# First layer's modulation summed in two halves of k-tiles, with part of the sums on TensorE

## The edit

The head is done in two halves of two k-tiles. A slab now holds 256 columns of shift and 256 of scale of the same two k-tiles, so that four slabs give one half of phase 0's modulation. In each of the first half's slabs VectorE sums two of the four k-tiles and TensorE the other two, as matmuls of the weights by a column of cond; in the second half's, VectorE sums four, four, four and two. The first two column blocks of phase 0 each run their first chunk when the first half is ready (both chunks come in one slab, pair_block), and their second chunk when the second half is. The row scaling moves from ScalarE to VectorE, in column blocks. c and the identity have their own small loads ahead, the rest of the constants is loaded later by ScalarE's queue, and SyncE issues the first slabs before it waits for the cleared buffers. The sums of phase 1's modulation stand one block later. The rest of the diff, not shown, is semaphores, counts, and two waits for the constants.

```diff
@@ -101,8 +101,14 @@
...
 
-ADA_HEAD = 8
 PHASES, PHASE_W, PHASE_A = 4, 12, 8
+HALVES, HALF_A = 2, 4
+ADA_HEAD = HALVES * HALF_A
+
+
+BY_VECTOR = ((2, 2, 2, 2), (4, 4, 4, 2))
+
+PARTS = ((0, 5), (32, 2))
 FIRST = PHASES * PHASE_W
 MIXED, HEADS_W = 128, 137
 
@@ -317,11 +329,19 @@
...
-            sp.wait_ge(set_up, 2)
-            sp.dma_start(cst[:, :], d["constants"]).then_inc(small_landed, 16)
+            sp.dma_start(stage[0:KT, 0, 0:P], d["c"].rearrange("a (r q) -> (a r) q", q=P)).then_inc(c_landed, 16)
+            w = d["sgu_w_in"][0]
+            ada0, ada1 = d["ada_w"][0], d["ada_w"][1]
+
+            def half_sums(h, a):
+
+                part = lambda m: lambda s: s.rearrange("p (k m n) -> p k m n", k=4, m=2)[:, :, m, :]
+                load(sp, n, (part(0), kslab(ada0, a, h * S, S), LAND - 16), (part(1), kslab(ada0, a, D + h * S, S), 16))
+
+            for a in range(3):
+                half_sums(0, a)
...
@@ -331,19 +351,36 @@
...
+            sp.wait_ge(set_up, 2)
             for place, source in small:
                 sp.dma_start(place, source).then_inc(small_landed, 16)
-
-            w = d["sgu_w_in"][0]
-            ada0, ada1 = d["ada_w"][0], d["ada_w"][1]
-            for a in range(8):
-                load(sp, n, (whole(), kslab(ada0, a % 4, a // 4 * 4 * NB), LAND))
+            half_sums(0, 3)
+
+            def pair_block(h):
+
+                sp.wait_ge(ada_read, 1 if h == 0 else 4)
+                block_of = lambda e: lambda s: s[:, e * CW:(e + 1) * CW].rearrange("p (k n) -> p k n", k=2)
+                load(sp, n, (block_of(0), kslab(w, h, W2, NB, 2), LAND - 16), (block_of(1), kslab(w, h, W2 + NB, NB, 2), 16))
+
+            def phase_ada(p, a):
+
+                col = p + 1 + a // 4 * 4 if p < 3 else 8 + a // 4
+                if (p, a) == (0, 1):
+                    sp.wait_ge(ada_read, 5)
+                load(sp, n, (whole(), kslab(ada0, a % 4, col * NB), LAND))
+
+            pair_block(0)
+            for a in range(HALF_A):
+                sp.wait_ge(ada_read, min(a + 2, 4))
+                half_sums(1, a)
+            pair_block(1)
+            phase_ada(0, 0)
...
-                for j in range(PHASE_W):
+                for j in range(HALVES if p == 0 else 0, PHASE_W):
                     load(sp, n, (whole(), kslab(w, p, W2 + j * NB if j < 8 else (j - 8) * NB), LAND))
-                    if j < PHASE_A:
-                        col = p + 1 + j // 4 * 4 if p < 3 else 8 + j // 4
-                        load(sp, n, (whole(), kslab(ada0, j % 4, col * NB), LAND))
+                    a = j - 1 if p == 0 else j
+                    if a < PHASE_A:
+                        phase_ada(p, a)
...
@@ -608,25 +645,39 @@
...
+            act.dma_start(cst[:, C_ID:C_ID + P], d["constants"][:, C_ID:C_ID + P]).then_inc(ident_landed, 16)
             for t in range(T):
-                act.dma_start(x[:, t, :], d["x"][0, t * P:(t + 1) * P, :]).then_inc(x_landed, 16)
-            act.wait_ge(vec_kept, 1)
-            nc.scalar.activation(cond[:, :], va[:, A_C:A_C + KT], ACT.Silu).then_inc(cond_ready, 1)
-            act.wait_ge(x_landed, 32)
-            act_squares(act, n, lambda t: x[:, t, :])
+                act.dma_start(x[:, t, :], d["x"][0, t * P:(t + 1) * P, :]).then_inc(x_tile[t], 16)
+            act.wait_ge(c_turned, 1)
+            nc.scalar.activation(cond[:, :], ps[:, 7, P // 2:P // 2 + KT], ACT.Silu).then_inc(cond_ready, 1)
+            for t in range(T):
+                act.wait_ge(x_tile[t], 16)
+                if t:
+                    act.wait_ge(n_ss, t)
+                nc.scalar.activation(junk, x[:, t, :], ACT.Square, accum_out=ss[:, t:t + 1]).then_inc(n_ss, 1)
+            n.sq.base += 2
             act_root(act, n)
-            act.wait_ge(n_rstd, n.nrm.base)
-            for t in range(T):
-                nc.scalar.activation(y[:, t, :], x[:, t, :], ACT.Copy, scale=rstd[:, t:t + 1]).then_inc(n_out, 1)
-            for g in range(8):
+
...
+            def half_modulated(h):
+
+                act.wait_ge(scales, h + 1)
+                act.wait_ge(xt_kept, h + 1)
+                for k in range(2 * h, 2 * h + 2):
+                    ins = nc.scalar.activation(tf[:, h, k % 2 * S:(k % 2 + 1) * S], xt[:, k, :], ACT.Identity,
+                                               bias=mod[:, 0, k:k + 1], scale=hscale[:, k:k + 1])
+                ins.then_inc(t_kept, 1)
+                act_split(act, n, 1, a_hi[:, 2 * h:2 * h + 2, :], modulated=True, fresh=True)
...
@@ -650,16 +701,23 @@
...
+            turned_kept(0)
+            turned_kept(1)
             hi_next(act, n, 0)
-            modulated(0)
-            for k in range(1, AHEAD):
-                hi_next(act, n, k)
+            half_modulated(0)
+            turned_kept(2)
+            hi_next(act, n, 1)
+            for g in range(3, 8):
+                turned_kept(g)
+            hi_next(act, n, 2)
+            half_modulated(1)
             for p in range(PHASES):
                 for j in range(PHASE_W):
-                    act_steps(act, n, 2)
+                    act_steps(act, n, (3, 1)[j] if p == 0 and j < HALVES else 2)
...
-                    if p < 3 and j == 9:
+                        act.dma_start(cst[:, C_TRI:C_END], d["constants"][:, C_TRI:C_END]).then_inc(cst_landed, 16)
+                    if p < 3 and j == (10 if p == 0 else 9):
...
@@ -1244,25 +1302,78 @@
...
+            def half_sum(h, a):
+
+                k = n.raw.base % RAWS
+                dve.wait_ge(landed[k], LAND * (n.raw.base // RAWS + 1))
+                kts = BY_VECTOR[h][a]
+                for j in range(kts):
+                    w, c = raw[:, k, j * NB:(j + 1) * NB], cond[:, 4 * a + j:4 * a + j + 1]
+                    if a == j == 0:
+                        if h:
+                            dve.wait_ge(ada_acc, h)
+                        ins = nc.vector.tensor_scalar(ps[:, 6, :], w, c, None, ALU.mult)
+                    else:
+                        dve.wait_ge(dv_step, n.dv.at())
+                        done = a == HALF_A - 1 and j == kts - 1
+                        ins = nc.vector.scalar_tensor_tensor(out=(acc, acc_s)[h][:, :] if done else ps[:, 6, :], in0=w, scalar=c, in1=ps[:, 6, :],
+                                                             op0=ALU.mult, op1=ALU.add)
+                    if a == HALF_A - 1 and j == kts - 1:
+                        ins.then_inc(ada_acc, 1)
+                        n.sums.base += 1
+                    else:
+                        ins.then_inc(dv_step, 1)
+                        n.dv.base += 1
+                raw_done(dve, n)
+
+            def half_modulated(h):
+
+                pair = lambda a: a.rearrange("p (m k) -> p m k", m=2)[:, :, 2 * h:2 * h + 2]
+                dve.wait_ge(ada_summed, h + 1)
+                at, parts = PARTS[h]
+                then(dve, n, nc.vector.tensor_reduce(agg[:, :], ps[:, 7, at:at + 4 * parts].rearrange("p (a q) -> p q a", q=4), AX, ALU.add))
+                nc.vector.tensor_tensor(pair(mod[:, 0, 0:32]), agg[:, :].rearrange("p (m k) -> p m k", m=2),
+                                        pair(vb[:, B_ADA:B_ADA + 32]), ALU.add).then_inc(ada_kept, 1)
+                n.ada.base += 1
+                dve.wait_ge(ada_kept, 1 + n.ada.base)
+                k2 = slice(2 * h, 2 * h + 2)
+                nc.vector.scalar_tensor_tensor(out=hscale[:, k2], in0=mod[:, 0, 16 + 2 * h:18 + 2 * h], scalar=1.0,
+                                               in1=va[:, A_PRE + 2 * h:A_PRE + 2 * h + 2], op0=ALU.add, op1=ALU.mult).then_inc(scales, 1)
...
+            def half_split(h):
+
+                n.kept.base += 1
+                dve.wait_ge(t_hi, h + 1)
+                nc.vector.tensor_tensor(a_lo[:, 2 * h:2 * h + 2, :], tf[:, h, :].rearrange("p (k s) -> p k s", k=2),
+                                        a_hi[:, 2 * h:2 * h + 2, :].bitcast(F32), ALU.subtract).then_inc(t_lo, 1)
+                n.tg.base += 1
...
             dve.wait_ge(cond_ready, 1)
-            early = (ps[:, 6, :], ps[:, 5, :])
-            ada_sum(dve, n, 0, acc, early)
+            half_sum(0, 0)
+            half_sum(0, 1)
             n.sq.base += 2
             dve.wait_ge(n_ss, n.sq.base)
-            nc.vector.tensor_scalar(var[:, :], ss[:, :], 1.0 / D, EPS, ALU.mult, ALU.add).then_inc(n_var, 1)
-            ada_sum(dve, n, 1, acc, early)
-            dve.wait_ge(n_sd, n.nrm.base + 1)
-            nc.vector.reciprocal(rstd[:, :], sd[:, :]).then_inc(n_rstd, 1)
-            n.nrm.base += 1
-            ada_sum(dve, n, 2, acc, early)
-            ada_sum(dve, n, 3, acc, early)
-            for a in range(3):
-                ada_sum(dve, n, a, acc_s, early)
-            ada_keep(dve, n, 0, 0)
-            ada_sum(dve, n, 3, acc_s, early)
+            dve_root(dve, n, D)
+            normal_block(0)
+            half_sum(0, 2)
+            normal_block(1)
+            dve.wait_ge(vec_turned, 1)
```

(168 more changed lines are left out.)

## The program it belongs to

```python
cond = jax.nn.silu(c)
for i in range(DEPTH):
    mod = cond @ ada_w[i] + ada_b[i]          # 2048 -> 3 x 2048
    shift, scale, gate = jnp.split(mod, 3, axis=-1)
    h = rms_norm(x, pre_g[i]) * (1 + scale[:, None, :]) + shift[:, None, :]
    if i % N_MIXERS == 0:
        y = sgu_mixer(h, sgu_w_in[j], ...)    # begins with h @ w_in, 2048 -> 3 x 4096
...
```

## The kernel as it stood

| what | value |
|---|---|
| time, median of 3 runs | 2589.05 us (2586.72 to 2590.45) |
| span of the profiled execution | 2587.7 us |
| PE busy | 2523.5 us, 98% of the span |
| DVE busy | 1635.7 us, 63% |
| ACT busy | 1358.7 us, 53% |
| chain that ended last | PE 92%, DVE 4%, issue 2%, ACT 2%, DMA 0% |
| mean granted TensorE clock | 0.991 |

### Its profile

How to read it: one execution, slowest core, us unless ns; L and a number is a source line. 1 busy time by engine, 2 the same in 40 slices (tenths; PEclk the granted TensorE clock), 3 DMA queues, 4 the chain that set the end, 5 groups by cost and what they waited for, 6 DMA issues and landing times.

```text
span 2587.7 us, 33489 instructions
## 1 busy us (share of the span) xinstructions
PE 2523.5 (98%) x11958; PEld 2085.6 (81%) x11958; DVE 1635.7 (63%) x2516; ACT 1358.7 (53%) x1918; POOL 413.8 (16%) x288
## 2 busy tenths in 40 slices
PE   4999999999998999998999999999999999999999
PEld 3788788888887888887887788788888888888887
DVE  7779987767677677766655554555545545545544
ACT  4555664444447455555476666654544444444443
POOL 0155462111020000010000000034100011110111
PEclk8999999999999999999999999999999999999999
DMA  9989877778785766654545454555565555565554
GB/s 350 314 276 340 293 250 256 270 278 285 254 290 155 217 208 199 201 179 153 183 152 173 152 163 148 177 176 182 180 195 186 188 195 184 190 195 180 184 189 147
DMA packets 363831, 549.06 MB, mean 212 GB/s; under 512 B 32332, under 2 KB 126128, under 8 KB 363312
## 3 DMA queue, kind: packets, MB, share of 16 engines
q1 hardware_dynamic: 361872, 541.24, 63.3%
q10 hardware_dynamic: 1824, 6.04, 0.6%
HBM read 545.13 MB, written 2.10 MB: 211 GB/s over the span
## 4 chain that ended last, share of the span: by engine, by line
PE 92%; DVE 4%; issue 2%; ACT 2%; DMA 0%; SPq 0%; POOL 0%; ACTq 0%; DVEq 0%; POOLq 0%
PE ps L1943 54%; PE ps L1948 27%; PE ps L1928 1%; PE ps L1930 1%; PE ps L1929 1%; DVE ps L1050 1%; PE ps L2019 1%; DVE lo L1021 1%; PE ps L1968 1%; PE ps L2249 1%; PE ps L2248 1%; ACT hi L437 1%; PE ps L2123 1%; PE ps L2036 0%; PE ps L2040 0%
## 5 line engine op out<-in xcount | busy, mean ns | idle before, releaser
L1021 DVE TENSOR_TENSOR lo<-raw,hi 128x1024 fp32r<-128x1024 f32 x838 | 1083.6, 1304 | 747.5 <-ACT hi L437 746.7
L437 ACT ACTIVATE hi<-raw 128x1024 fp32r<-128x1024 f32 x838 | 881.2, 1058 | 763.7 <-PE ps L1948 677.0
L1943 PE MATMUL ps<-hi,a_hi 128*128 128x512 f32 (+1 forms) x2144 | 852.9, 398 | 6.8 <-issue 4.7
L1943 PE MATMUL ps<-hi,a_lo 128*128 128x512 f32 (+1 forms) x2144 | 838.1, 391 | 0.0
L1948 PE MATMUL ps<-lo,a_hi 128*128 128x512 f32 (+1 forms) x2144 | 575.2, 390 | 0.6 <-DVE lo L1021 0.6
L1943 PEld LDWEIGHTS ps<-hi,a_hi 128*128 128x128 f32 x2144 | 404.6, 189 | 95.5 <-issue 11.6
L1948 PEld LDWEIGHTS ps<-lo,a_hi 128*128 128x128 f32 x2144 | 403.4, 188 | 86.3 <-DVE lo L1021 1.5
L1943 PEld LDWEIGHTS ps<-hi,a_lo 128*128 128x128 f32 x2144 | 404.6, 189 | 79.6
L1943 PE MATMUL ps<-hi,b_hi 128*128 128x512 f32 x1024 | 404.1, 395 | 0.3 <-ACT y L769 0.3
L1943 PE MATMUL ps<-hi,b_lo 128*128 128x512 f32 x1024 | 399.3, 390 | 0.0
L1948 PE MATMUL ps<-lo,b_hi 128*128 128x512 f32 x1024 | 274.3, 390 | 0.0
(11 more groups left out here) (290 smaller groups left out, 1904.3 us busy)
## 6 DMA issues: line engine op xcount, KB each, us to landing
raw<-in_ada_w SPq DMA_DIRECT2D x96, 1024.0 KB
raw<-in_sgu_w_in SPq DMA_DIRECT2D x96, 1024.0 KB
raw<-in_w_up SPq DMA_DIRECT2D x64, 1024.0 KB
raw<-in_w_down SPq DMA_DIRECT2D x64, 1024.0 KB
raw<-in_w_in SPq DMA_DIRECT2D x42, 1024.0 KB
raw<-in_sgu_w_out SPq DMA_DIRECT2D x32, 1024.0 KB
raw<-in_w_in SPq DMA_DIRECT2D x128, 256.0 KB
raw<-in_mla_w_in SPq DMA_DIRECT2D x33, 512.0 KB
```

The lines of the kernel that those rows point to most:

```text
L437: nc.scalar.activation(hi[:, q % CHUNKS, :], raw[:, r % RAWS, q % 2 * CW:(q % 2 + 1) * CW], ACT.Copy).then_inc(hi_ready, 1)
L1021: nc.vector.tensor_tensor(lo[:, q % CHUNKS, :], raw[:, r % RAWS, q % 2 * CW:(q % 2 + 1) * CW], hi[:, q % CHUNKS, :].bitcast(F32), ALU.subt ...
L1943: nc.tensor.matmul(ps[:, 2 * s + t, 0:width], x[:, k0 + j, t * P:(t + 1) * P], hi[:, c, w], start=begins, stop=False)
```

## Measured

The edit hardly moved the run time (+0.32%).

The kernel after the change took 2595.41 us (median of 6 runs, 2593.34 to 2598.59) against 2587.99 us before (6 runs, 2586.72 to 2590.45): 1.0032 times as long, 95% interval 1.0021 to 1.0043, or 7.4 us more. The profiled execution took 2598.59 us, 3.2 us above its median, and its span is 2596.8 us against 2587.7.

What follows compares the result with a forecast made beforehand. TensorE, saturated after the head, was taken as the bound; two early chunks of 2.72 us, with the full phase still near 44 us, save about 5.5 of 2589 us, giving 2583.5 us, range 2577 to 2588.

Steps and rivals of the forecast that it cites:

- the start of the full phase: End of the head, all four k-tiles ready: put at about 44 us, no earlier than the 43.49 before.
- the two chunks done early: Head of phase 0: two chunks at 2.72 us each run before the rest is ready, taking 5.4 us out of later work.
- The first half: Head, first two k-tiles: four slabs at about 1.4 us of VectorE each, first matmul at about 27 us.
- The second half: Head, last two k-tiles: fourteen of sixteen on VectorE at 0.69, 9.6 us, from about 30 to near 40 us.
- reduction, scaling and split: Head, behind the last sums: 7.3 us as before, less about 3 us because TensorE sums the columns.
- The slower clock at the restart: TensorE restarting for the full phase: the slower clock may be paid again; no size given.
- Modulation one block later at the border: Phase borders: with VectorE's longer in-order queue, could start the full phase 9 us later, 2592 us; slower by over 0.2%: 0.07.

## Review

### Why the prediction was wrong

It said that the change would save about 5.5 us; it cost 7.4. The step that failed is the start of the full phase, the point from which TensorE has all four k-tiles of its input and works on without waiting for the head: it was put at 44 us, about where it had been (43.49), and came at 50.50. That is the main cause of the outcome: it ate what the two chunks done early had won, so the head gave nothing back. The rest of the loss comes from two small moves in the same change: the rest of the constants loaded from ScalarE's queue behind the spatial weights, which the prediction did not mention, and phase 1's modulation one block later. In the profiled execution TensorE stood 0.66 us behind the kernel before once the head was done, 4.94 after the first of the two, and 7.72 after the second. With both undone (the sums for phase 1 still one block later) and the halved head kept, the kernel took 2591.36 us beside a before of 2588.50, 2.9 us more (0.05% to 0.24%), not 7.4 (0.21% to 0.43%). By these medians some 8.4 of the 12.9 us between forecast and result lie with the head and some 4.5 with the two moves; the two intervals just meet, so the shares are rough.

- **The two chunks done early.** Right: they ran, 5.4 us of later work at full clock. Even by its own figures the forecast should have taken off the half microsecond from 43.49 to 44. But the full phase started at 50.50, and this term, mis-sized by 6.5 us, ate the gain: the second half's sums began 5.0 us late and took 1.6 us longer. What stands behind them (reduction, scaling and split) was put at 4.3 us and took 4.3.
- **The first half.** The first chunk was put at 27 us and came at 32.37. The prediction priced VectorE's half of the sums (1.4 us a slab; measured 1.5) and put TensorE's half at nothing. A slab's two k-tiles are sixteen pairs of weight load and matmul on TensorE and took 3.43 us there, where sixteen such pairs took 1.84 us at 41.87. VectorE took 1.5 us for its two. So the half that was handed over was the longer one, by more than double at this pace. TensorE ran from 11.8 to 29.2 us without a pause while VectorE stood idle 4.7 and 3.0 us for it. By the prediction's sum, work given back to VectorE should cost time. With the constants' load out of the way, and three k-tiles of four on VectorE in place of two, the first chunk came at 30.07 in place of 32.05, the full phase at 48.75 in place of 50.56, and TensorE's lag was 2.0 us lower, though the run time did not resolve it (2593.48 against 2594.17 us). So TensorE's sums hold some 2 of the 5 us; what holds the rest was not taken apart.
- **The second half.** Put at 30 to 40 us, it ran from 35.0 to 46.2. It began late by the five microseconds of the first half, and each multiply-add took 0.78 us, not 0.69. In the code they now form one chain, each waiting for the one before, where two chains alternated; that this is the cause was not tried by itself.
- **The slower clock at the restart.** It was said that it may be paid again, and it was: between 46 and 60 us the granted clock is 0.76, and the first chunk of the full phase took 4.51 us (50.50 to 55.01), not the 2.72 of a chunk at full clock. But the kernel before pays it as well: its first chunk took 5.25 us (43.49 to 48.74), at a granted clock of 0.77 between 40 and 60 us. So it is no part of the loss.
- **The constants' load.** The prediction did not mention it. Issued behind the spatial weights it held ScalarE for 4.66 us, with the evictions and the rounding behind it; TensorE stopped for 2.43 us and restarted at the lower clock, 4.28 us in all. With the load issued in phase 1 (0.34 us) the stop was gone and the time 5.4 us above before; with the two loads exchanged the issues took 0.34 and 0.92 us and there was no stop either. In the kernel before the same load, in the same place, held ScalarE for the same 4.66 us, and TensorE's lag moved by only 0.17 us there. So the long issue alone is not the cause; it is the long issue at a place where ScalarE had little lead left. The Trainium skill's page "DMA: Bandwidth & Descriptors", section "Issuing engines are not separate DMA queues", says that starting a transfer costs its sequencer a time that is usually small beside the transfer. The traces agree for most issues here (0.34 us for this load ahead of the spatial weights, which then landed 7.2 us after its start), and not for this one (4.66 us, of 11.4 to landing).
- **Modulation one block later at the border.** Together with VectorE's longer queue this was named as the way to a slower kernel, with a full phase 9 us later and as the less likely case. That it costs time was right: 3.2 us of ScalarE (scaling and split) fall a block nearer to phase 1, and VectorE comes late to the copies of the turned spatial weights that TensorE waits for (4.75 us in place of 2.58). That it comes late because slabs are given back late is argued from the order of the work, not tried by itself. Put back, the wait was 2.6 us again; added alone to the kernel before, the wait was 4.0 us and the kernel took 2.2 us more (0.02% to 0.20%). But it did not delay the full phase, as the prediction had it; that start was 7.0 us later than before for the reasons above.

What stays open: how much the stop costs in the usual run, since its 4.28 us come from an execution above the median and undoing it lowered the median by 2.0 us with overlapping intervals; how much of the head's delay is TensorE's sums, which ran at half pace; and the 2.9 us that stay with both moves undone. The head's lag in that trace is 1.75, and at the 771st chunk 0.35 is left of it, so this execution does not show where they lie.

### What to carry to other kernels

Work handed to an idle engine to shorten a sum must be priced by that engine's own rows at that place, and its queue order checked, before the half that was taken away is counted as gain. A head start of two chunks is worth only as much as the point where the full stream begins; when that slips by the same amount, nothing is won. A transfer that moves to another engine's queue holds that engine for as long as its issue takes, so every load that moves "out of the way" needs a look at what stands ahead of it in its new queue and at how much lead the engine has there: the same 4.66 us stopped TensorE in one kernel and not in the other.

### What the runs showed of the hardware

- The same load of the constants took 0.34 us to issue on ScalarE's queue in an idle place or ahead of the spatial weights, and 4.66 us right behind them, in two different kernels to the hundredth. Which limit it meets is not shown.
- Sixteen pairs of a 128x128 weight load and a one-column matmul took 3.41 to 3.43 us at 20 and 24 us, and 1.84 us at 41.87: the first are at half the pace, although the windows of the profile list a granted clock of 1.00 for both stretches. The trace's first clock record, to full, stands at 37.01 us; what is listed ahead of it is not recorded. The Trainium skill's page "TensorE: Matmul & The Clock Gate", section "What's actually happening", says that the throttled state is the default and activity releases it. The pace in this trace agrees with that default, and the clock listed ahead of the first record does not; TensorE had been at work without a pause from 11.80 to 29.2 us at this pace, so what released it is not shown.
- At one place TensorE waited 2.5 to 2.6 us in three traces; behind it the granted clock fell in one (0.96 from 110 to 150 us) and not in the two others (1.00), which gained 1.55 and 1.68 us on the first at this place.
